# Two-layer encoder on one core: three banks for the turned attention tiles, sums and gate mixing moved to other banks

**Trace summary.** The page is one execution under the profiler, slowest core; times in us unless marked ns, Lnnn a source line. Parts: engine busy times, 40 slices in busy tenths (PEclk is TensorE's granted clock), DMA queues, the critical chain, the costliest instruction groups (busy, mean ns, idle before and its releaser), DMA issues.

```text
span 1483.5 us, 19468 instructions
## 1 busy us (share of the span) xinstructions
PE 1455.1 (98%) x6872; PEld 1197.7 (81%) x6872; DVE 734.2 (49%) x1123; ACT 698.5 (47%) x1134; POOL 682.9 (46%) x343
## 2 busy tenths in 40 slices
PE   9999999999999999999999999999999999999997
PEld 7777689888888888888878777988888888888885
DVE  7648579353455410545254776771535544024533
ACT  6578556353344422444355885553534444224432
POOL 2545358534443454354445543684344354435351
PEclk9999999999999999999999999999999999999998
DMA  5320225412232333232323102463022332323231
GB/s 202 117 71 15 72 90 170 139 44 73 72 107 90 113 101 98 86 108 79 119 82 102 55 29 86 128 185 99 15 99 60 112 113 86 113 86 101 74 95 57
DMA packets 38889, 138.76 MB, mean 94 GB/s; under 512 B 4448, under 2 KB 4704, under 8 KB 38560
## 3 DMA queue, kind: packets, MB, share of 16 engines
q1 hardware_dynamic: 37296, 133.20, 28.6%
q10 hardware_dynamic: 1520, 4.56, 0.9%
HBM read 135.64 MB, written 2.10 MB: 93 GB/s over the span
## 4 chain that ended last, share of the span: by engine, by line
PE 77%; issue 10%; DVE 5%; POOL 4%; ACT 4%; DMA 0%; SPq 0%; POOLq 0%; DVEq 0%
PE ps L1470 25%; PE ps L1472 25%; PE ps L1471 25%; POOL w_lo L377 4%; PE ps L1628 1%; ACT work L664 1%; DVE small L1162 1%; ACT h_hi L743 0%; DMA raw<-blocks_d 0%; ACT arena L672 0%; DVE arena L1328 0%; ACT h_hi L752 0%; DVE arena L1188 0%; DVE work L1005 0%; PE ps L1659 0%
## 5 line engine op out<-in xcount | busy, mean ns | idle before, releaser
L377 POOL TENSOR_TENSOR w_lo<-raw,w_hi 128x1024 fp32r<-128x1024 f32 x244 | 593.7, 2451 | 663.3 <-ACT w_hi L512 663.3
L512 ACT ACTIVATE w_hi<-raw 128x1024 fp32r<-128x1024 f32 x247 | 255.0, 1054 | 326.6 <-PE ps L1472 323.9
L1470 PE MATMUL ps<-h_hi,w_hi 128*128 128x512 f32 (+1 forms) x1040 | 406.1, 390 | 1.8 <-DVE h_lo L1058 1.0
L1472 PE MATMUL ps<-h_hi,w_lo 128*128 128x512 f32 (+1 forms) x1040 | 403.1, 388 | 0.0
L1471 PE MATMUL ps<-h_lo,w_hi 128*128 128x512 f32 (+1 forms) x1040 | 403.1, 388 | 0.0
L1470 PE MATMUL ps<-arena,w_hi 128*128 128x512 f32 (+1 forms) x648 | 240.8, 372 | 0.0
L1472 PE MATMUL ps<-arena,w_lo 128*128 128x512 f32 (+1 forms) x648 | 238.8, 369 | 0.0
L1471 PE MATMUL ps<-arena,w_hi 128*128 128x512 f32 (+1 forms) x648 | 238.6, 368 | 0.0
L1470 PEld LDWEIGHTS ps<-h_hi,w_hi 128*128 128x128 f32 x1040 | 195.3, 188 | 45.2 <-issue 3.2
L1471 PEld LDWEIGHTS ps<-h_lo,w_hi 128*128 128x128 f32 x1040 | 195.3, 188 | 40.7 <-issue 1.0
L1472 PEld LDWEIGHTS ps<-h_hi,w_lo 128*128 128x128 f32 x1040 | 195.3, 188 | 40.2
(11 more groups left out here) (200 smaller groups left out, 1815.6 us busy)
## 6 DMA issues: line engine op xcount, KB each, us to landing
raw<-blocks_d SPq DMA_DIRECT2D x247, 512.0 KB, 3.5
work<-memT_d ACTq DMA_DIRECT2D x2, 1024.0 KB, 4.8
x<-xT_d SPq DMA_DIRECT2D x3, 512.0 KB, 7.9
work<-ln_d ACTq DMA_DIRECT2D x2, 512.0 KB, 3.6
outT_d<-work SPq DMA_DIRECT2D x4, 256.0 KB, 2.5
outT_d<-work ACTq DMA_DIRECT2D x4, 256.0 KB, 2.7
x<-xT_d SPq DMA_DIRECT2D x2, 256.0 KB, 4.8
raw<-blocks_d SPq DMA_DIRECT2D x2, 256.0 KB, 5.1
```

What stands on the lines that cost most here:

```text
L377: gp.tensor_tensor(w_lo[:, b % SPLIT, :], raw[:, b % RAW, :], w_hi[:, b % SPLIT, :].bitcast(F32), ALU.subtract).then_inc(lo_done.sem, 1)
L512: act.activation(w_hi[:, b % SPLIT, :], raw[:, r, :], ACT.Copy).then_inc(hi_done.sem, 1)
L1470: pe.matmul(out, a_hi, b_hi, start=first, stop=False)
L1472: return pe.matmul(out, a_lo, b_hi, start=False, stop=last)
```

**Timings so far.**

- time, median of 3 runs (lowest to highest): 1486.0 us (1485.4 to 1487.34)
- profiled execution: its own time / its span: 1485.25 us / 1483.5 us
- PE (matmul) busy: 1455.1 us, 98%
- PEld (weight load) busy: 1197.7 us, 81%
- DVE, ACT, POOL busy: 734.2, 698.5, 682.9 us
- mean granted TensorE clock: 0.995
- chain that ended last: PE 77%, issue 10%, DVE 5%, POOL 4%, ACT 4%

**Reference program.**

```python
for l in range(DEPTH):                                  # DEPTH = 2
    proj = rmsnorm(x, norm_mix_g[l]) @ w_in[l]
    h_q, h_kv, k_pe, h_sg = split(proj)                 # 256, 128, 32, 2 x 512 columns
    o_mla = mla_mixer(...)      # 8 heads; q = rmsnorm(h_q) @ w_uq, k and v from rmsnorm(h_kv) @ w_ukv,
                                # rotary part shared; softmax(q k^T * 96**-0.5) v over 512 x 512
    o_sg = spatial_gating_mixer(...)  # u, v = gelu(h_sg); u * (w_s[h] @ layernorm(v) + b_s) in chunks of 128
    x = x + concat(rmsnorm(o_mla), rmsnorm(o_sg)) @ w_out[l]
    x = x + memory_attention(rmsnorm(x), rmsnorm(mem))  # 4 heads of 256 into 256 memory tokens
    x = x + conv_ffn(rmsnorm(x))                        # 1024 -> 2 x 2816, width-3 conv, silu(g) * up -> 1024
return rmsnorm(x)
```

**Modification.**

- The turned tiles go through banks 0, 1 and 2 (`i % 3`) and not 0 and 1; a turn waits for the low part of the tile three steps ago and not two.
- The spread sums go into the values' bank (3), as a 128 x 128 transpose with the sums read from partitions 64 to 127, one step later (t = 1 for TensorE, t = 2 for ScalarE's copy). The values of the head are then summed in partitions 0 to 63 of that bank.
- The keys of later pairs are projected into the query's bank (4) and not bank 2; waits between queries and keys are added.
- The gate mixing starts at step (4, 0) and not (3, 2); two of its four parts go into bank 3 and two into bank 4. Gating, its squares, variance and root follow.
- In ScalarE's stream, the first layer's sine comes after the squares of the first norm; the splits of two weight blocks move from the loop to behind it; squares of outputs 1 and their sum move one step.
- TensorE makes the latent sums after two and not one of the four blocks of the `u` projection.

```diff
--- before.py
+++ after.py
@@ -94,14 +94,16 @@
 SPLIT_STEPS = ((2, 0), (2, 3), (2, 3), (3, 0))
 SPLIT_TILES = (2, 0, 3, 1)
 
-MIX_STEPS = ((3, 2), (3, 3), (4, 2), (4, 3))
-
-GATED_STEPS = ((5, 0), (5, 2), (5, 2), (5, 3))
-GATED_VAR, GATED_ROOT = (5, 3), (6, 0)
+MIX_STEPS = ((4, 0), (5, 0), (5, 0), (5, 1))
+MIX_BANKS = (3, 3, 4, 4)
+GATE_STEPS = ((4, 0), (5, 0), (5, 1), (5, 2))
+
+GATED_STEPS = ((5, 3), (5, 3), (6, 0), (6, 0))
+GATED_VAR, GATED_ROOT = (6, 0), (6, 1)
 SCALED_STEP = (6, 1)
 
-SQUARE_STEPS = ((4, 3), (6, 1), (7, 1))
-ADD_STEPS = ((6, 2), (7, 2))
+SQUARE_STEPS = ((4, 3), (6, 0), (7, 1))
+ADD_STEPS = ((6, 1), (7, 2))
 
 
 class Signal:
@@ -319,10 +321,7 @@
             return (4, 6)[h] if h < 2 else 4
 
         def k_bank(p):
-            return 5 if p == 0 else 2
-
-        def sum_bank(h):
-            return 2 if h < HEADS - 1 else 1
+            return 5 if p == 0 else 4
 
         block = ctx.enter_context(nc.Block())
 
@@ -580,14 +579,13 @@
                             split_first()
                         elif t % 2 == 0:
                             split(t // 2)
-                        if t == 6:
-                            act.wait_ge(trig_dve, 1)
-                            act.activation(turn_q[64:128, 0, :], work[64:128, 0, :], ACT.Sin).then_inc(trig_act, 1)
                         if t == 1:
                             square(0, MIX, 0)
                         if t >= 1:
                             square(0, MIX, t)
                     act.sem_inc(x_ready.sem, x_ready.start)
+                    act.wait_ge(trig_dve, 1)
+                    act.activation(turn_q[64:128, 0, :], work[64:128, 0, :], ACT.Sin).then_inc(trig_act, 1)
                 else:
                     for b in range(AHEAD):
                         split(b)
@@ -670,14 +668,14 @@
                     if t == 0 and h >= 2:
                         need(pv_mm, h - 1)
                     act.activation(pt_hi[h % 2][:, :, P * t:P * t + P],
-                                   ps[i % 2][:, :].rearrange("p (k q) -> p k q", k=TT), ACT.Copy)\
+                                   ps[i % 3][:, :].rearrange("p (k q) -> p k q", k=TT), ACT.Copy)\
                         .then_inc(pth_done.sem, 1)
 
                 def copy_sums(h):
                     need(spread, h + 1)
                     if h > 0:
                         need(o_done, h)
-                    act.activation(rsum, ps[sum_bank(h)][0:64, :], ACT.Copy).then_inc(rsum_done.sem, 1)
+                    act.activation(rsum, ps[B_PV][64:128, :], ACT.Copy).then_inc(rsum_done.sem, 1)
 
                 def square_output(t):
 
@@ -720,7 +718,7 @@
                     if i + 3 < HEADS * TT:
                         exps(i + 3)
                     turned_hi(i)
-                    if t == 0 and h >= 1:
+                    if t == 2 and h >= 1:
                         copy_sums(h - 1)
                     if t == 0 and h == 0:
                         ahead(B_HEAD[1])
@@ -733,10 +731,8 @@
                             k_even((h + 2) // 2)
                         else:
                             k_second((h + 2) // 2)
-                    if t == 2 and h in (2, 4, 6):
+                    if t == 2 and h in (2, 4):
                         ahead(B_V + 4 + h // 2)
-                    if (h, t) == (7, 0):
-                        ahead(B_OUT)
                     for c in range(TT):
                         if (h, t) == STAT_STEPS[c]:
                             need(vmean, 1)
@@ -761,6 +757,8 @@
                 gate_turned(3)
                 copy_sums(HEADS - 1)
                 square_output(3)
+                ahead(B_V + 7)
+                ahead(B_OUT)
 
                 act.dma_start(memT, memT_d).then_inc(mem_in.sem, 16)
                 wide_root(MLA, 0)
@@ -1185,7 +1183,7 @@
                     need(pth_done, i + 1)
                     h, t = divmod(i, TT)
                     c = slice(P * t, P * t + P)
-                    dve.tensor_tensor(pt_lo[h % 2][:, :, c], ps[i % 2][:, :].rearrange("p (k q) -> p k q", k=TT),
+                    dve.tensor_tensor(pt_lo[h % 2][:, :, c], ps[i % 3][:, :].rearrange("p (k q) -> p k q", k=TT),
                                       pt_hi[h % 2][:, :, c].bitcast(F32), ALU.subtract).then_inc(ptl_done.sem, 1)
 
                 def gated_heads(n):
@@ -1196,7 +1194,7 @@
                         else:
                             need(used, B_WS + 1)
                         us = u[:, :, SG_HD * s:SG_HD * s + SG_HD]
-                        dve.scalar_tensor_tensor(out=us, in0=ps[2][:, (s % 2) * 256:(s % 2) * 256 + 256]
+                        dve.scalar_tensor_tensor(out=us, in0=ps[MIX_BANKS[n]][:, (s % 2) * 256:(s % 2) * 256 + 256]
                                                  .rearrange("p (c d) -> p c d", c=TT),
                                                  scalar=par[:, C_BS + s:C_BS + s + 1], in1=us,
                                                  op0=ALU.add, op1=ALU.mult).then_inc(gated.sem, 1)
@@ -1248,8 +1246,8 @@
                         dve.scalar_tensor_tensor(out=vt[:, g, :], in0=vt[:, g, :], scalar=sm_t[:, g:g + 1],
                                                  in1=ln_gb[:, 1, :], op0=ALU.mult, op1=ALU.add).then_inc(vn_done.sem, 1)
 
-                    if (h, t) in MIX_STEPS:
-                        gated_heads(MIX_STEPS.index((h, t)))
+                    if (h, t) in GATE_STEPS:
+                        gated_heads(GATE_STEPS.index((h, t)))
                     if (h, t) == GATED_VAR:
                         need(gated_sq, TT)
                         dve.tensor_scalar(sm_v, gsum, 1.0 / SG, EPS, ALU.mult, ALU.add).then_inc(s_v.sem, 1)
@@ -1566,7 +1564,7 @@
                         cols=[slice(0, 128), slice(128, 256), slice(256, 384), slice(320, 448)],
                         between=mixers_norm)
                 need(s_v, 1)
-                project_tokens(B_U, BA, h_hi, h_lo, lambda k: None, between=latent_sums, at=1)
+                project_tokens(B_U, BA, h_hi, h_lo, lambda k: None, between=latent_sums, at=2)
 
                 block_ready(B_WV)
                 wh, wl = halves(B_WV, 512)
@@ -1587,6 +1585,9 @@
                     wh, wl = halves(b, BLK)
                     if h >= 2:
                         need(qf_done, h)
+                        if h % 2:
+                            need(kl_done, h // 2 + 1)
+                            need(kst_done, h // 2 + 1)
                     else:
                         need(vl_done, 2 * h + 1)
                     for k in range(2):
@@ -1599,10 +1600,7 @@
                     b = B_HEAD[p]
                     wh, wl = halves(b, BLK)
                     c = slice(4 * P, 4 * P + 2 * NOPE)
-                    if p > 1:
-                        need(rsum_done, 2 * p - 2)
-                    elif p == 0:
-                        need(vl_done, 2)
+                    need(*((qf_done, 2 * p + 1) if p > 0 else (vl_done, 2)))
                     product3(ps[k_bank(p)][:, :], wh[:, 0, c], wl[:, 0, c], ckv_hi[:, 0, :], ckv_lo[:, 0, :],
                              True, True).then_inc(used.sem, 1)
 
@@ -1623,10 +1621,13 @@
 
                 def turn(i):
                     need(exp_done, i + 1)
-                    need(*((ptl_done, i - 1) if i >= 2 else (vg_done, 4)))
+                    need(*((ptl_done, i - 2) if i >= 3 else (vg_done, 4)))
                     for k in range(TT):
-                        last = pe.transpose(ps[i % 2][:, P * k:P * k + P], e[i % 4][:, P * k:P * k + P], ident[:, :])
+                        last = pe.transpose(ps[i % 3][:, P * k:P * k + P], e[i % 4][:, P * k:P * k + P], ident[:, :])
                     last.then_inc(turned.sem, 1)
+
+                def mixed(h):
+                    return 2 * sum(b == B_PV and m <= (h + 1, 1) for m, b in zip(MIX_STEPS, MIX_BANKS))
 
                 def attend(h, ks=range(TT)):
 
@@ -1634,6 +1635,8 @@
                         need(ptl_done, TT * h + TT)
                         if h > 0:
                             need(o_done, h)
+                        if mixed(h):
+                            need(gated, mixed(h))
                     c = slice(VD * h, VD * h + VD)
                     for k in ks:
                         last = product3(ps[B_PV][0:VD, :], v_hi[:, k, c], v_lo[:, k, c],
@@ -1644,19 +1647,14 @@
                 def spread_sums(h):
 
                     need(hrec_done, h + 1)
-                    if h == HEADS - 1:
-                        need(ptl_done, HEADS * TT)
-                    elif h > 0:
+                    if h > 0:
                         need(rsum_done, h)
-                    if h in (0, 2, 4):
-                        need(kl_done, h // 2 + 2)
-                        need(kst_done, h // 2 + 2)
-                    mixed_heads = 2 * sum(m < (h + 1, 0) for m in MIX_STEPS)
-                    if mixed_heads:
-                        need(gated, mixed_heads)
+                        need(o_done, h)
+                    if mixed(h):
```

(22 more changed lines are left out.)

**Outcome.** Slower: a run takes 1.3% more time than it did.

The changed kernel takes 1505.97 us (median of 4 runs, 1505.86 to 1506.04) against 1485.74 us for the kernel before: a ratio of 1.0134, 95% interval 1.0116 to 1.0151. It is 20 us slower. The forecast was 1479.4 us, 1473 to 1486 us.

A forecast was written before the change was run, and what follows sets the result against it. TensorE was taken to bound the attention loop without being kept full. Gains of 7.5, 2 and 1 us less costs of 1.9 and 2 us gave 6.6 us off 1486.0 us: 1479.4 us, between 1473 and 1486 us.

The forecast's parts named there:

- the list of its costs: Over the whole change: longer weight loads of the sums, 1.9 us, and new waits around the gate mixing, 2 us.
- the moved weight splits: Two splits put behind the attention loop: said to fall where ScalarE waits for TensorE anyway, with no cost in the sum.
- 7.5 us of waits for a turned tile's bank: Attention loops: TensorE waits 4.0 and 3.5 us for VectorE to empty a bank; three banks should remove most.
- 2 us of new waits: Attention loops: gate mixing holds the values' bank over a head's change and spreading waits for gating; 2 us over both layers.
- strongest objection: Loops: sharing the values' bank chains spread, copy, values, gating; 1 us at each of 14 spreads, about 1490 us; slower: 0.12.
- The 128-column sums: Spread sums in the loops: weight load 140 ns against 110 ns, so 64 of them cost 1.9 us more.
- The sine behind the squares: At the start, the first norm's sum waits 1.5 and 1.1 us; moving the sine should give back about 1 us.
- the lost clock: Attention loop, first layer: granted clock 0.95 in one stretch; part should come back, with no size of its own.
- 2 us of hidden time: Attention loops: 512-column products starting a score or value sum run long, hiding waits in busy time; 2 us comes back.

**Why the prediction was wrong.**

The forecast was 6.6 us faster, to 1479.4 us; the kernel became 20.2 us slower. The main cause is the smallest edit, one digit, which the forecast did not price at all: the latent sums are made after two blocks of the `u` projection and not after one. With that digit changed alone in the kernel before, the time went from 1484.1 to 1500.3 us (1495.4 us in its fastest run). With it alone put back in the changed kernel, the time was 1493.9 us, 12 us less than the changed kernel's 1506.0. The step of the forecast that failed is thus the list of its costs: it had no term for this edit, and put another, the moved weight splits, at nothing.

**How one block later costs 12 us.** TensorE is in no hurry for the latent norms themselves. But VectorE, which works in order, makes the query's scale (L1121 to L1124) behind them and ahead of the low part of the values (L1128), and the next query projection waits for that low part to leave its bank. VectorE in the changed kernel, first layer (start us, us, engine, line):

```profile
56.33 0.68 DVE L1121 TENSOR_TENSOR work<-work 128x512 f32<-128x512 f32 x1
57.05 2.78 DVE L1122 SCALAR_TENSOR_TENSOR work<-work 128x512 f32<-128x512 f32 x1
59.86 2.77 DVE L1123 SCALAR_TENSOR_TENSOR work<-work 128x512 f32<-128x512 f32 x1
62.66 2.72 DVE L1124 TENSOR_TENSOR turn_q<-turn_q,work 128x512 f32<-128x512 f32 x1
65.42 2.48 DVE L1128 TENSOR_TENSOR arena<-ps,arena 128x512 fp32r<-128x512 f32 x4
```

The same in the kernel before, lines 2 lower:

```profile
52.63 0.68 DVE L1123 TENSOR_TENSOR work<-work 128x512 f32<-128x512 f32 x1
53.35 2.77 DVE L1124 SCALAR_TENSOR_TENSOR work<-work 128x512 f32<-128x512 f32 x1
56.16 2.89 DVE L1125 SCALAR_TENSOR_TENSOR work<-work 128x512 f32<-128x512 f32 x1
59.08 0.69 DVE L1126 TENSOR_TENSOR turn_q<-turn_q,work 128x512 f32<-128x512 f32 x1
62.19 2.48 DVE L1130 TENSOR_TENSOR arena<-ps,arena 128x512 fp32r<-128x512 f32 x4 [2.42 <-ACT arena L637]
```

Before, this stretch ended with 2.42 us to spare. Now it starts 3.7 us later, and its last operation takes 2.72 us instead of 0.69. Both together, 5.7 us, are more than the 2.42 us of slack: the low part of the values starts 3.2 us later. TensorE comes to that point earlier than before, since the 1.5 us wait ahead of the latent sums is gone, and stands for 5.0 us. The slow operations are those beside GpSimd, which subtracts three weight blocks one after the other from 56.7 to 64.8 us in the changed kernel (before, it ended the second of two at 58.5 us, ahead of the last operation):

```profile
56.66 8.18 POOL L376 TENSOR_TENSOR w_lo<-raw,w_hi 128x1024 fp32r<-128x1024 f32 x3 [4.52 <-ACT w_hi L511]
```

The Trainium skill has a rule for this, in SBUF — State Buffer, section "SBUF: two separate sides": the port pair that VectorE (with two SBUF inputs) and GpSimd share is "an **exclusive lock**, not a bandwidth split", so that the one that comes second waits until the other's instruction has ended. The trace agrees: 0.69 us alone, 2.7 to 2.8 us beside subtractions of 2.4 us, about the rest of a subtraction and its own 0.69 us.

The gap is then paid a second time. TensorE came out of it at the half clock, 1.2 GHz of 2.4: matmuls of 0.63 us, started every 0.43 us, where at full clock they are 0.39 us, started every 0.23 us. In the first layer:

```profile
66.25 0.77 PE L1468 MATMUL ps<-arena,w_hi 128*128 128x512 f32 x1 [4.99 <-DVE arena L1128]
66.82 0.63 PE L1469 MATMUL ps<-arena,w_hi 128*128 128x512 f32 x1
67.25 0.63 PE L1470 MATMUL ps<-arena,w_lo 128*128 128x512 f32 x1
67.67 0.63 PE L1468 MATMUL ps<-arena,w_hi 128*128 128x512 f32 x1
...
69.96 0.39 PE L1468 MATMUL ps<-arena,w_hi 128*128 128x512 f32 x1
```

Two gaps of 5.0 us and about 4 us of slow running (1.7 us in the first layer, 2.5 us in the second, by the granted clock of the 5 us windows) make about 14 us. The two stretches that end at the first turned tile of a layer grew by 12.1 us together, mostly because one wait of 1.5 us of the kernel before, ahead of the first layer's latent sums, is gone. The cause was shown from a second side: with the sums left late, but the four operations for the query's scale put behind the low part of the values, the changed kernel took 1493.5 us. Those 12.5 us are as much as putting the sums back gave. How the loss divides between the later start and GpSimd's subtractions was not tried by a run.

**Second cause: splits behind the loop.** The forecast said that the two weight splits fall where ScalarE waits anyway and cost nothing. For ScalarE that is right. But each split has a GpSimd subtraction behind it, and these came to lie beside VectorE's correction of the output norm, one operation of which went from 0.68 to 1.87 us. TensorE's wait for the first normed tile went from 1.0 to 3.8 us in all, and in the second layer it again cost clock, some 1.7 us. Putting the splits back into the loop gave 4.2 us (1493.9 to 1489.7 us). The step that failed is that only the engine that runs the moved instruction was considered.

**The gain in the loop.** The forecast was that most of 7.5 us of waits for a turned tile's bank go. They did, to 2.3 us, but others took their place: in the changed loops TensorE waits 4.0 us for a head's output before it may spread sums into the shared bank, 1.6 us for a query tile to leave the bank that keys and mixing now share, and 1.9 us for the gating. Only the last was in the sum, as 2 us of new waits, and that estimate was good. From the profiled executions, all waits of TensorE in the second layer's loop and the loop's length, at a granted clock of 1.00 in each kernel:

| kernel | waits, us | first turned tile to last sum of output squares, us |
|---|---|---|
| before | 4.5 | 86.5 |
| changed | 6.0 | 88.6 |
| changed, latent sums and splits put back | 6.7 | 89.3 |
| the same, two banks for turned tiles | 7.3 | 89.7 |
| the same with two banks, spread sums in a bank of their own | 6.4 | 89.0 |

The length follows the sum of the waits. The third bank is worth 0.4 us in this loop (in the first layer's 91.2 us became 89.3, but there the clock was 0.98 with two banks and 1.00 with three), although it takes away 7.8 us of waits over both layers: with two banks and everything else moved, the waits for a turned tile's bank are 10.1 us, more than the 7.5 us before, so the other moves made them longer. In time, three banks instead of two gave 1.7 us (1491.4 to 1489.7 us), with overlapping intervals.

The forecast's strongest objection was that waits at the 14 spreads, 1 us each, undo the gain, at 1490 us. With latent sums and splits put back 1489.7 us was measured, but that the two numbers meet is luck. Four spreads waited about 1 us for a head's output and two 0.6 us for the gating, 5.1 us and not 14. And with two turn banks, a bank of their own for the sums gained nothing that could be measured, 1.0048 of the kernel before against 1.0051.

**Small terms.** The 128-column sums were put at 1.9 us, from the weight load of 140 against 110 ns. The load did go to 137 ns, but a group of four such transposes that runs straight on takes 0.60 us in both kernels, so they cost nothing that the traces show. The sine behind the squares was to give 1 us of two waits of 1.5 and 1.1 us that the forecast put down to the first norm. It misread one: the 1.5 us stood ahead of the latent sums, at about 40 us. It went away when those sums were made later, and came back when they were put back. The other, 1.1 us ahead of the first norm's sum, is 1.1 us in the changed kernel too and 0.7 to 1.1 us in the kernels made from it, so the sine gave 0.4 us at most. Of the lost clock, which was to come back in part, nothing did: the first layer's loop has a mean of 0.98 before and after. The estimate of 2 us of hidden time was not tested by itself.

**What stays open.** With latent sums and splits undone, 5.6 us are still lost (1489.7 against 1484.1 us). In the profiled executions the loop takes 89.3 us in each layer at a granted clock of 1.00, against 88.2 us at 0.98 and 86.5 us at 1.00 before. That is 3.9 us of the 4.3 us between the two spans, so the loss lies in the loops and their waits. No run tells apart what each of the moves gives to it: the later gate mixing and its banks, the keys in the query's bank, and the spread sums one step later.

**What to carry to other kernels.**

Price every edit of a change by itself, the smallest ones first: moving the start of a side chain is free only as long as its slack on each in-order engine is larger than the move and whatever its operations grow by in their new place (3.7 and 2.0 us here), and that slack (2.4 us here) can be read in the trace as the idle time ahead of the last instruction of the chain. Follow a moved instruction to the engines that it sets to work, since their work can slow a third engine down, as GpSimd's subtractions did VectorE's here. A wait taken away on the bound engine is a gain only if nothing else of the same step becomes ready at the same later time: compare the sum of all its waits, not the one that was aimed at.

**What the runs showed of the hardware.**

A VectorE operation on two SBUF operands of 128 x 512 took 0.69 us alone and 2.7 to 2.9 us while GpSimd subtracted weight blocks of 2.4 us each, in both kernels. With VectorE reading one operand from PSUM, the four low parts of the values took 2.48 us in both kernels, 0.62 us each, with a GpSimd subtraction of 2.38 or 2.40 us beside most of them.

Behind a single 5 us gap TensorE ran at the half clock, for 3.5 and 4.9 us of dense work in the two layers of the changed kernel. Behind a wait of 2.1 us it ran at the half clock for about 3 us, behind one of 1.7 us at the same place of the other layer at full clock. What a gap of 5 us costs is not fixed: in the kernel before with the same edit the half clock lasted 4.4 and 3.4 us behind it. One execution of that kernel, the one with the trace, took 1495.4 us and three took 1500.2 to 1500.8 us, at mean granted clocks of 0.993 and 0.990; where those three lost it is not shown.
